# Hybrid decoder layer on 8 cores: the norm's mean taken off by adding DMAs inside SBUF, the first half's sums first, the root by log and exp, V compact

**Profiler page.** How to read it: one execution, slowest core, us unless ns; L and a number is a source line. 1 busy time by engine, 2 the same in 40 slices (tenths; PEclk the granted TensorE clock), 3 DMA queues, 4 the chain that set the end, 5 groups by cost and what they waited for, 6 DMA issues and landing times.

```text
span 698.8 us, 11279 instructions; the slowest of 8 cores (694.6 to 698.8 us)
## 1 busy us (share of the span) xinstructions
PE 534.0 (76%) x3691; PEld 275.3 (39%) x3746; DVE 499.7 (72%) x743; ACT 306.7 (44%) x681; POOL 60.0 (9%) x96
## 2 busy tenths in 40 slices
PE   0111115399999999999999999999933999999980
PEld 0111112145445457545555455554411444444430
DVE  4000000069999989999999989999998787468773
ACT  1111111135312267528988988998644244012111
POOL 5211113001000000000000000001110000000000
PEclk9999999579999999999999999999975999999995
DMA  8999999989744963358099373656999781174312
GB/s 137 188 188 190 186 186 188 189 231 169 133 61 65 141 102 60 64 93 126 19 154 150 62 121 62 92 90 102 162 117 112 91 263 60 61 241 180 121 60 120
DMA packets 22296, 89.76 MB, mean 128 GB/s; under 512 B 4288, under 2 KB 5472, under 8 KB 15712
## 3 DMA queue, kind: packets, MB, share of 16 engines
q0 software_dynamic: 13840, 76.58, 62.1%
q1 hardware_dynamic: 8400, 12.46, 6.5%
HBM read 139.00 MB, written 8.79 MB: 211 GB/s over the span
## 4 chain that ended last, share of the span: by engine, by line
PE 59%; DMA 21%; another core or an unknown queue 9%; issue 3%; DVE 3%; ACT 2%; POOL 0%; DVEq 0%; POOLq 0%; SPq 0%; ACTq 0%
PE psf L648 39%; DMA wb<-wada 14%; PE psf L823 11%; DMA wres<-wslabs 3%; DMA wb<-wslabs 2%; PE psf L758 2%; PE psf L771 2%; PE psf L692 2%; PE psf L746 2%; DMA vT<-xs 2%; PE psf L659 1%; DVE vT L1160 1%; ACT zT L959 1%; DVE vT L1051 1%
## 5 line engine op out<-in xcount | busy, mean ns | idle before, releaser
L1051 DVE SCALAR_TENSOR_TENSOR vT<-uT,cpk,vT 128x512 f32<-128x512 f32 (+1 forms) x390 | 315.4, 868 | 3.5 <-ACT vT L886 1.0
L648 PE MATMUL psf<-hT,wb 128*128 128x512 bf16 (+1 forms) x1310 | 258.1, 350 | 3.8 <-DMA wb<-wslabs 1.6
L648 PEld LDWEIGHTS psf<-hT,wb 128*128 128x128 bf16 x1344 | 115.2, 97 | 129.1 <-issue 1.5
L648 PE MATMUL psf<-chl,wb 128*128 128x2 bf16 x768 | 23.4, 165 | 101.8 <-DMA wb<-wada 101.8
L999 DVE COPY mtmp<-psf 128x2 f32<-128x2 f32 x16 | 2.5, 159 | 115.9 <-PE psf L648 115.9
L840 ACT ACTIVATE hT<-xst,modT,s1T 128x640 bf16<-128x640 f32 (+1 forms) x32 | 26.5, 862 | 113.4 <-DVE s1T L1004 69.6
L648 PEld LDWEIGHTS psf<-chl,wb 128*128 128x128 bf16 x768 | 22.3, 101 | 106.5 <-issue 105.1
L823 PE MATMUL psf<-woutb,yTa 128*128 128x512 bf16 x252 | 60.0, 379 | 0.5 <-DVE sgcT L1116 0.3
L823 PE MATMUL psf<-woutb,sgcT 128*128 128x512 bf16 x250 | 60.0, 379 | 0.3
L968 ACT ACTIVATE sq<-vT,nmean 128x2048 bf16<-128x2048 f32 x8 | 16.0, 2000 | 85.3 <-DVE nmean L1148 85.3
L910 ACT ACTIVATE P<-psf,nm 128x161 f32<-128x161 f32 x128 | 48.7, 395 | 5.0 <-DVE nm L1059 4.8
(11 more groups left out here) (95 smaller groups left out, 544.4 us busy)
## 6 DMA issues: line engine op xcount, KB each, us to landing
wb<-wada POOLq DMA_DIRECT2D x24, 1024.0 KB, 20.1
wb<-wslabs POOLq DMA_DIRECT2D x19, 1024.0 KB, 11.2
woutb<-wout POOLq DMA_DIRECT2D x16, 512.0 KB, 22.9
vT<-xs SPq DMA_DIRECT2D x8, 1024.0 KB, 10.9
out<-vT POOLq DMA_DIRECT2D x8, 1024.0 KB, 4.3
xst<-xT POOLq DMA_DIRECT2D x8, 640.0 KB, 24.6
xst<-xT POOLq DMA_DIRECT2D x8, 512.0 KB, 30.6
wres<-wslabs POOLq DMA_DIRECT2D x2, 1024.0 KB, 27.0
```

What stands on the lines that cost most here:

```text
L648: ins = e.matmul(out, lhsT=l, rhs=r, start=(i == 0), stop=(i == len(pairs) - 1))
L1051: e.scalar_tensor_tensor(out=acc[:, lo:lo + n], in0=ub[:, 2 + j + lo:2 + j + lo + n], scalar=cpk[:, C_CW + r * 31 + j:C_CW + r * 31 + j + ...
```

**Timings so far.**

- time, median of 3: 699.85 us (699.81 to 701.69)
- profiled execution: 700.37 us; span of the slowest core 698.8 us, of the eight cores 694.6 to 698.8
- busy share of the span: PE 76%, PE weight load 39%, DVE 72%, ACT 44%, POOL 9%
- chain that ended last: PE 59%, DMA 21%, another core or an unknown queue 9%, DVE 3%, issue 3%, ACT 2%
- conv taps, DVE: 390 instructions, 315.4 us
- PE in 520 to 530 us: busy 0.00 of 10 us, granted clock 0.50
- PE in 530 to 540 us: busy 4.95 of 10 us, granted clock 0.50
- PE in 540 to 660 us: busy 117.5 of 120 us, granted clock 0.98 to 1.00
- sixteen subtractions of the mean, DVE: 626 to 686 ns each
- attention over, w_pw's two loads issued: 488.6 us
- multiplications and SiLUs of the first half: 525.6 to 534.8 us
- first matmul of the output product: 552.8 us
- ACT in 470 to 480 us: busy 9.57 of 10 us
- DMA engines in 480 to 550 us: full (share 1.00 to 1.08)

**Computes.**

```python
mod = (silu(c) @ w_ada + b_ada); shift, scale, gate = split(mod, 3)
proj = (x * (1 + scale) + shift) @ w_in
q, k, v, g_attn, glu_a, glu_b, g_conv = split(proj)
y_attn = banded_sink_attention(q, k, v, rel_bias, sinks) * silu(g_attn)   # window 128, 16 heads, 4 KV heads
u = glu_a * sigmoid(glu_b)                                                # 1024 channels
u = depthwise_causal_conv(u, width 31) + conv_b
u = silu(layer_norm(u over the 1024 channels, ln_g, ln_b))                # the norm of the change
y_conv = (u @ w_pw + b_pw) * silu(g_conv)
y = concat([y_attn, y_conv]) @ w_out
x = layer_norm(ALPHA * x + gate * y, ln_g, ln_b)
```

**Change tried.**

- The planner wants all eight first-half sums (channel blocks 0 to 7) ahead of the eight second-half sums. The first half's sums use banks 2 and 3 of the four-bank ring; from the slab C 2 on the ring has only banks 0 and 1. They no longer wait for the end of attention; the mean (MU) still does.
- The conv chains are ordered so that the first halves of all blocks come before the second halves of 5, 7 and 6, and two chains are open at once instead of three.
- The mean is stored negated, and the sixteen DVE subtractions go. For each half, one DMA that GpSimd issues adds the mean (`mu_sb`, repeated 8 times, f32) to `vT` in SBUF.
- The root and the reciprocal (ACT Sqrt, then a DVE reciprocal) become Ln and then Exp with scale -0.5, both on ACT.
- V is stored without its zero padding (64 columns for each KV head instead of 192), a memset of it on GpSimd goes, and each PV matmul writes half of the partitions.
- w_pw is two tiles: one in the space freed by V, loaded early, and one over the first half of `qT`, loaded after attention step 16. Four w_out pieces change their places and two their waits.

```diff
--- before
+++ after
@@ -42,9 +42,10 @@
 ITERS = [(g, b) for g in range(4) for b in range(8)]
-SUMS = [(c, tg) for c in range(6) for tg in range(2)] + [(6, 0), (7, 0), (6, 1), (7, 1)]
-CHAINS = [(0, 0), (1, 0), (0, 1), (1, 1), (3, 2), (2, 2), (4, 0), (4, 1), (6, 0), (7, 0), (5, 2), (7, 1), (6, 1)]
-LIVE = 3
+SUMS = [(c, tg) for tg in range(2) for c in range(8)]
+NARROW = ("C", 2)
+CHAINS = [(0, 0), (1, 0), (0, 1), (1, 1), (3, 2), (2, 2), (4, 2), (6, 0), (5, 0), (7, 0), (5, 1), (7, 1), (6, 1)]
+LIVE = 2
 FIRST = [("Ga", 0, 0), ("Gb", 0, 0)]
...
@@ -107,10 +110,14 @@
             return BANKS[row[1]]
-        return 6 + row[1] % 2 if row[0] == "PW" and row[1] >= 8 else ring["next"] % 4
+        if row[0] == "PW" and row[1] >= 8:
+            return 6 + row[1] % 2
+        return ring["next"] % (2 if row[0] == "pe" and units.index(row[1]) >= narrow else 4)
 
...
         return [("conv", r, 30, p) for rr, p in CHAINS if rr == r]
+
+    first_late = min(n for n in range(16) if SUMS[n][1] == 1)
 
@@ -123,13 +130,13 @@
         if k == "wpw":
-            return [("PV", 31)]
+            return [("S", 15)] if row[1] == 0 else [("done", 0)]
         if k == "wout":
...
             if kc < 6:
-                return [("S", 15 if kc < 4 else 31)]
+                return [("S", 31) if kc < 4 else ("PV", 31)]
             return [("E2", 31)] if kc == 6 else [("done", piece_after[kc])]
@@ -165,25 +172,27 @@
             c, tg = SUMS[n]
-            return [("Y", 31), ("glu", 7, 1), ("gsb", 7)] + [t_ for t_ in taps_done(c) if t_[3] in (2, tg)] + ([("LS", n - 2)] if n >= 2 else [])
+            return [("glu", 7, 1), ("gsb", 7)] + [t_ for t_ in taps_done(c) if t_[3] in (2, tg)] + ([("LS", n - 2)] if n >= 2 else [])
         if k == "LS":
-            return [("LT", n)]
+            last = ("pe", units[narrow - 1])
+            wide = [last] + [free_of(ring["last"][b]) for b in (2, 3) if last in fin]
+            return [("LT", n)] + (wide if n == 0 else [("Y", 31)] if n == first_late else [])
         if k == "MU":
-            return [("LS", m) for m in range(16) if SUMS[m][1] == n] + [("TS", 7 + 8 * (n - 1))] * n
-        if k in ("VA", "VB", "SD", "VR"):
-            before = {"VA": "MU", "VB": "VA", "SD": "VB", "VR": "SD"}[k]
+            return [("PV", 31)] + [("LS", m) for m in range(16) if SUMS[m][1] == n] + [("TS", 0), ("VA", 0)] * n
+        if k in ("VA", "VB", "SD"):
+            before = {"VA": "MU", "VB": "VA", "SD": "VB"}[k]
             return [(before, n)] + ([("TM", 7)] if n and k == "VA" else [])
         if k == "TS":
-            return [("MU", n // 8)]
+            return [("MU", n)]
         if k == "TM":
-            return [("TS", n), ("VR", n // 8)] + ([("Z", n - 2)] if n >= 2 else [])
+            return [("TS", n // 8), ("SD", n // 8)] + ([("Z", n - 2)] if n >= 2 else [])
         if k == "Z":
...
         if k == "WO":
-            banks = [("VB", 0)] if n == 0 else [("EW", n - 3)] if n >= 3 else [
+            banks = [("Y", 31)] if n == 0 else [("EW", n - 3)] if n >= 3 else [
                 free_of(ring["last"][b]) for b in (2 * n - 2, 2 * n - 1) if b in ring["last"]]
...
@@ -272,8 +281,8 @@
                 tab = table_of(row) if eng == "act" else None
-                key = start - bonus.get(row[0], 0.0) if eng == "pe" else start if eng == "dma" else start + (
-                    0.6 if row[0] == "conv" else -0.5 if row[0] in ("VA", "VB", "VR") else 0.0) + (0.7 if tab not in (None, state["table"]) else 0.0)
+                key = start - bonus.get(row[0], 0.0) if eng in ("pe", "dma") else start + (
+                    0.6 if row[0] == "conv" else -0.5 if row[0] in ("VA", "VB") else 0.0) + (0.7 if tab not in (None, state["table"]) else 0.0)
                 rank = (key, n) if eng == "dma" else (key, at, n)
...
@@ -359,7 +370,8 @@
     o_V = o_kT + 4608
-    o_P = o_V + 9 * 4 * 192 * 2
+    o_w1 = o_V + 9 * 4 * 64 * 2
+    o_P = o_w1 + 9216
     o_sig = o_P + 13376
@@ -404,7 +416,7 @@
     kT = sb("kT", [128, 2, TT], BF16, o_kT)
-    Vz = sb("Vz", [128, 9, 4, 192], BF16, o_V)
+    Vc = sb("Vc", [128, 9, 4, 64], BF16, o_V)
     P32 = [sb("P32%d" % i, [128, 4, KS], F32, o_P + i * 2592) for i in range(2)]
@@ -416,13 +428,13 @@
     zT = sb("zT", [128, 8, 2, 1024], BF16, o_vT)
-    wpwb = sb("wpwb", [128, 8, 1024], BF16, o_kT)
+    wpwb = [sb("wpwb%d" % i, [128, 4, 1024], BF16, o_) for i, o_ in enumerate((o_qT, o_w1))]
     vbb = [sb("vbb%d" % i, [128, 512], BF16, o_sig + i * 1024) for i in range(2)]
...
     tnorm = [sb("tnorm%d" % i, [128, 512], F32, o_P + 8192 + i * 2048) for i in range(2)]
-    wout_at = [o_g0, o_g0 + 4096] + [o_qT + i * 4096 for i in range(4)] + [o_P] + \
+    wout_at = [o_g0, o_g0 + 4096, o_qT + 8192, o_qT + 12288, o_kT, o_kT + 4096, o_P] + \
               [o_wb + i * 4096 for i in range(6)] + [o_hT + i * 4096 for i in range(3)]
@@ -465,7 +477,7 @@
     last_sum = {tg: [n for n in range(16) if SUMS[n][1] == tg][-1] for tg in range(2)}
-    sum_bank = [(4, 5), (6, 7)]
+    sum_bank = [(2, 3), (6, 7)]
     wo_base = [4 * 512, 0, 2 * 512]
...
@@ -578,8 +590,10 @@
                     e.wait_ge(s_unit, last_unit[0] + 1)
+                elif kc < 4:
+                    e.wait_ge(s_S, 32)
                 elif kc < 6:
-                    e.wait_ge(s_S, 16 if kc < 4 else 32)
+                    e.wait_ge(s_PV, 32)
                 elif kc == 6:
@@ -589,15 +603,15 @@
             def wpw_load(half):
-                e.wait_ge(s_PV, 32)
-                e.dma_start(out=wpwb[:, half * 4:(half + 1) * 4, :], in_=wpw_d.ap()[:, half * 4:(half + 1) * 4, :]
+                if half == 0:
+                    e.wait_ge(s_S, 16)
+                e.dma_start(out=wpwb[half][:, :, :], in_=wpw_d.ap()[:, half * 4:(half + 1) * 4, :]
                             ).then_inc(d_wpw, 16)
...
             x_load(1)
-            e.memset(A(Vz, 0, [[1, 9 * 4 * 192]]), 0.0).then_inc(s_zero, 1)
             ada_load(3)
@@ -619,6 +633,10 @@
                     wout_load(n)
+                elif what == "TS":
+                    e.wait_ge(s_mu, n + 1)
+                    e.dma_start(out=vT[:, :, n * 512:(n + 1) * 512], in_=A(mu_sb, 0, [[0, 8], [1, 512]]),
+                                accum_op=ALU.add).then_inc(d_ts, 16)
                 else:
@@ -765,21 +783,20 @@
                         e.wait_ge(s_y, i)
-                    n = 0
                     for hb in range(2):
                         for odd in range(2):
-                            ins = e.matmul(psf[:, O_BANK:O_BANK + 256],
-                                           lhsT=A(Vz, ((b + hb) * 4 + g) * 192 + (64 if odd == 0 else 0), [[1, 128]]),
+                            ins = e.matmul(A(psf, O_BANK, [[1, 256]], odd * 64, 64),
+                                           lhsT=A(Vc, ((b + hb) * 4 + g) * 64, [[1, 64]]),
                                            rhs=A(PT[i % 2], hb * 512 + odd * QB, [[128, 4], [2 * QB, 2], [1, QB]]),
-                                           start=(n == 0), stop=(n == 3))
-                            n += 1
+                                           start=(hb == 0), stop=(hb == 1), skip_group_check=True)
                     ins.then_inc(s_PV, 1)
...
                     if first and tg == 0:
-                        e.wait_ge(s_P32, 128)
+                        for prev in ring["sums"]:
+                            free_bank(prev)
                     if first and tg == 1:
@@ -793,20 +810,21 @@
                     if tg == 0:
+                        if f == 0:
+                            e.wait_ge(s_vb2, 1)
                         free_bank(ring["prev"][row])
...
                     bk = bank(row)
-                    group(psf[:, bk:bk + 512], [(wpwb[:, kc, f * 128:(f + 1) * 128], zT[:, kc, tg, 0:512])
+                    group(psf[:, bk:bk + 512], [(wpwb[kc // 4][:, kc % 4, f * 128:(f + 1) * 128], zT[:, kc, tg, 0:512])
                                                 for kc in range(8)]).then_inc(s_pw, 1)
...
                     if n == 0:
-                        e.wait_ge(s_vb2, 1)
                         e.wait_ge(s_y, 32)
...
@@ -873,8 +891,8 @@
                     elif typ == "V":
-                        e.activation(out=A(Vz, u[2] * 768 + 64, [[192, 4], [1, 64]]),
-                                     in_=A(psf, bk, [[64, 4], [1, 64]]), func=AF.Identity).then_inc(s_aev, 1)
+                        e.activation(out=A(Vc, u[2] * 256, [[1, 256]]),
+                                     in_=psf[:, bk:bk + 256], func=AF.Identity).then_inc(s_aev, 1)
                     else:
@@ -942,16 +960,19 @@
                     if tg:
-                        e.wait_ge(s_ts, 8)
+                        e.wait_ge(d_ts, 16)
+                        e.wait_ge(s_va, 1)
                     else:
...
                     bk = sum_bank[tg][0] * 512
-                    e.activation(out=mu_sb[:, :], in_=psf[:, bk:bk + 512], func=AF.Identity, scale=1.0 / 1024.0
```

(41 more changed lines are left out.)

**Predicted.** It took PE's 20.53 us wait for the serial norm chain, and DMA for the output product, as the bounds: 699.85 - 7 - 0.5, with 1 us of ring stalls against the gain, gave 693.5 us, range 684 to 706.

**Effect.** Change in run time: +3.3%.

The changed kernel takes 723.99 us (median), the kernel before 700.18 us on the same chip: ratio 1.033, interval 1.0297 to 1.0364, slower. The slowest core's span goes from 698.8 to 720.9 us.

What follows compares the result with a forecast made beforehand.

Steps and rivals of the forecast that it cites:

- the first half's mean is read near 496: Start of the norm: mean read once attention is over, some 4 us later than 492 because ACT is busy, instead of 514.67.
- the adding DMA takes 20 to 25 us with its queueing and lands near 518: First half's norm: 2 MB transfer replacing subtractions, about 9 us alone, 20 to 25 with destination reads and queued w_out loads.
- The danger named for the other side: Adding transfer over 40 us, or waiting behind w_out until PE resumes near 545: about 707 us; slower overall 0.23.
- PE resumes near 527, 8 us sooner: First pointwise product: starts near 527 instead of 535.05, after the transfer lands near 518 and eight multiplications and SiLUs follow.
- w_pw's loads leave the full queue (20 us): DMA queue ahead of the output product: w_pw's two loads, each as large as an 11.6 us slab load, leave, about 20 us.
- the adding DMA puts 13 back: DMA queue ahead of the output product: the adding transfer returns perhaps 13 us of load.
- this allows 7 us: Output product, bounded by DMA as well and begun at 552.8 before: the queue's net relief allows a gain of 7 us.
- the stretch at half clock gets 0.5 us shorter: PE's stretch at half clock: shorter, taking 0.5 us off the forecast time.
- stalls in the two-bank ring cost 1 us: Two-bank ring: its stalls take 1 us from the gain.
- PE is nearly full behind it until 672: Behind the output product's start: PE nearly full until 672, so the 7 us gain lasts to the end.
- The sum itself: Whole kernel: 699.85 - 7 - 0.5, less 1 us of gain for ring stalls, given as 693.5 us.

**Why the prediction was wrong.**

The prediction said 693.5 us; the changed kernel took 723.99 us, 1.033 times the kernel before.

The main cause: the change removed PE's 20.5 us gap ahead of the first pointwise product, but it made the last units of the input product end 18.6 us later, and the transfers that are released then, or held up with them, reached the path. The last five w_out loads went out at 529.4 instead of 510.7 us, and PE then waited 13.4 us for w_out where it had not waited before. The gate's write went out at 513.1 instead of 493.8 us, DVE waited 16.7 us for it, and the second half's mean, which stands behind that row, was read at 585.9 instead of 552.7 us. Without the five loads (the products used pieces already there) the changed kernel took 713.02 us, 1.0128 times the kernel before; that it is their lateness, and not their mere traffic, is read from the trace of the kernel before, where PE never waited for them. Three things moved or lengthened the stretch:

- The adding DMA: 14 us for 2 MB, where DVE's eight subtractions took 5. It held DVE 6.6 us and, through the in-order lists, the units on PE 5.8 us and the gate's write about as long; in the second half it cost 7.4 us of idle PE. Without the two DMAs and with nothing in their place the kernel took 713.82 us (ratio 1.0099). Put alone into the kernel before, they made it 1.0405 times as long, as they took 27.0 and 25.9 us beside other loads.
- The early sums: the last slab's load went out 13.3 us late (488.5 against 475.2), before any adding DMA, some 8 us of it in waits and at half clock, as PE was busy 5.54 of 10 us in 470 to 480. Their copies and squares fell on an ACT that was busy 9.57 of 10 us there, and the units had only two banks, of which ACT emptied none between 460 and 477 us. With DVE adding the mean instead of the DMAs, the rest of the change still took 1.0205 times the kernel before, with 18.3 us of waiting for w_out.
- The gate's write of 2,048 times 4 bytes, which was as slow before but went out in time, and the five conv taps that the planner had put behind the first gated row. With the write moved to the start of attention the changed kernel fell from 1.033 to 1.0259 times the kernel before, although the write held up other loads there; from the first mean to the last matmul the slowest core took 14 us less.

These parts overlap and do not add up: each shifts the others' waits. On the slowest core the last matmul ends at 701.2 instead of 679.0 us, 22 us later: 6.6 us were lost by the end of the first 16 output matmuls, 15.6 behind them. Of the 22, PE's waits behind 440 us give 11 (34.9 against 23.9 us, summed from the waits view with all its small rows). Stretches at the lower of the two clock levels (granted clock 0.5, 1.2 GHz), each behind a wait, give about 7 more: the first 16 matmuls after the waits at 477.95 and 610.37 took 6.03 and 6.37 us where 16 take 3.6, and the ones at 512.78, 562.86 and 636.38 lost 4.7 us together, against 2.7 us in the kernel before. Attention's matmuls between 472 and 478, the three at 561.63, and a stretch at 650 to 656 with a granted clock of 0.84 to 0.93, give about 2. The last 2 us are not assigned.

Point by point:

- That the first half's mean is read near 496 instead of 514.67: right, 493.4.
- That the adding DMA takes 20 to 25 us with its queueing and lands near 518: its direction was right and its size too high for the first, which took 14.05 us and landed at 508.6. The danger named for the other side, over 40 us in the queue, was not what happened.
- That PE resumes near 527, 8 us sooner, as the norm is done then: the time was 528.66, but by luck. The norm was done by 520; PE was still busy with the last units, which were late. The prediction counted only the norm's chain and so took the units' end, 510.7, as fixed. That is the step that failed first. The planner's own times (worked out from the lists of the two kernels, not measured) already put the last unit 7.8 us later than before.
- That w_pw's loads leave the full queue (20 us), the adding DMA puts 13 back, and this allows 7 us: the relief was there and even larger, the last of the five w_out loads landed 30.0 us after its issue instead of 41.4. What failed is that the issue was taken as fixed: it moved by 18.6 us. The output product began at 543.8 instead of 552.8, got through 13 matmuls, and had its next one only after the last w_out pieces at 561.6.
- That the stretch at half clock gets 0.5 us shorter: it went the other way, by about 7 us, as five stretches took the place of one.
- That stalls in the two-bank ring cost 1 us: mis-sized. Between 470 and 478 PE waited about 5 us and lost 2.4 us more at half clock behind it. The waits view names ACT's rows of attention, but PE had only these left to run because the next unit lacked a bank. The planner's times put the end of slab C 2 9.6 us later than before, and 3.4 us with four banks left in the ring; neither is a measurement.
- That PE is nearly full behind it until 672, so that the gain lasts: failed. The second half's mean went from 552.7 to 585.9 us, the second adding DMA stood on the path, and PE waited 7.4 and 2.4 us. (Before, the last matmul ended at 679.0, not 672.)
- The sum itself, 699.85 - 7 - 0.5 with 1 us of stalls added back, is 693.35; the prediction rounds it to 693.5.

What stays open: how much of the 13 us ahead of the adding DMA is ACT's extra work and how much the order of chains and the two-bank ring. They were not run apart, and neither were the compact V, the root by log and exp and the two w_pw tiles.

**What to carry to other kernels.**

When a change closes a gap on one engine, look for what else arrived during the gap: here the last five w_out loads, issued from 510.7 on, landed 22.5 to 41.4 us after their issue, the last of them near 554.2, while the output product that needs them began at 552.8 and came to that piece at about 555.6. So moving the product forward was worth little unless the loads moved as well. Trace each load back to what releases it, and ask whether the change moves the release. And a DMA put into in-order lists in place of engine work should be planned with its measured time in that stretch (14 to 27 us here, not 6), as every row behind its consumer waits with it.

**What the runs showed of the hardware.**

- An adding DMA of 2 MB (f32, source and destination in SBUF) took 13.7 to 14.4 us on the slowest cores when little stood ahead of it, 27.0 us behind a queue of w_out and w_pw loads, and 25.9 and 26.1 us while the other queue moved 4.2 MB. The write-out of 1 MB to HBM took 4.3 us in the kernel before, so the adding one took 1.6 times as long per byte.
- A DMA of 8 KB to HBM whose neighbouring elements of 4 bytes lie 512 bytes apart becomes 2,048 packets. Beside a full queue they take turns with its packets. The changed kernel in 540 to 545 us:

```profile
q0 software_dynamic: 190, 0.69, 112.0%
q1 hardware_dynamic: 189, 0.00, 4.8%
```

  The windows of 5 us behind it have 180 against 180 and 158 against 158. The 8 KB took 50.6 us, 61.5 in the kernel before, and `gate_bc` waited for them. The Trainium skill, "DMA: Bandwidth & Descriptors", section "Queues, rings and completion order", says that each DMA engine takes turns between the queues that it has work for, and drains a whole packet, typically of 9 to 17 descriptors, before it switches. The trace agrees on the turns, with 190 pieces of one queue against 189 of the other; how many pieces make a turn, these counts do not show. What the profile calls a packet is here a single piece, of 3.6 KB on average or of 4 bytes. The same page's "Rules for kernel authors" says that a non-contiguous last dimension becomes one descriptor per element; the trace agrees, with some 2,048 packets of 4 bytes.
- Where the other queue ran empty, the small packets went out in a burst (1,767 in 10 us), and the w_out loads behind it fell to 16 GB/s for 10 us with the engines counted as 92% busy; so a high busy share did not mean that bytes moved. It was seen in both runs without adding DMAs. With the same write moved to 242 us it came again there: 1,909 small packets in 5 us, then 22 GB/s for 10 us at a share of 1.02, and the slab loads between 240 and 290 us took a median of 22.8 instead of 8.3 us on the same core (0) of the changed kernel, which has no such write there. That it is the burst, rather than the small writes' presence in the queue before it, was not tried apart.
